# Transposes of the expert stage: from VectorE's 32x32 blocks to TensorE

### What is the reference?

```python
def expert_block(args):            # one block of rows of one expert
    xblk, e = args
    g, u = jnp.split(xblk @ w_gu[e], 2, axis=-1)   # (rows,1024) @ (1024, 2*3584)
    return (jax.nn.silu(g) * u) @ w_dn[e]          # (rows,3584) @ (3584,1024)
```

### Which lines change?

The 32x32 transposes of VectorE go. TensorE transposes each group's `hse` against the identity, three 128x128 blocks, after the first slab of the next group (the last group's after the first down slab); VectorE copies the result from PSUM into `hT`. The next job's gathered rows are transposed by TensorE in eight pieces after the seventh down slab, and ScalarE copies them from PSUM into `xg`. The weights are packed in plain order of channels, the first job's gather reads `ht` contiguously, and a job's rows come in one transfer instead of four. The waits follow.

```diff
-                for c in range(4):
-                    sp.dma_start(xt[32 * c:32 * c + 32, :, :], xs[bass.ds(j, 1), :, 256 * c:256 * c + 256]
-                                 .rearrange("a (g p) n -> (a p) g n", g=TG)).then_inc(x_full, 16)
+                sp.dma_start(xt[0:CAP, :], xs[bass.ds(j, 1), :, :].rearrange("a p n -> (a p) n")).then_inc(x_full, 16)
...
+            def take_rows(j, split=False):
+                for n in range(2):
...
+                    act.activation(xg[:, 4 * n:4 * n + 4, :], pp[n][:, 0:4 * CAP].rearrange("p (a b) -> p a b", b=CAP),
+                                   ACT.Copy).then_inc(e_xg, 1)
...
+                    if u == GU_SLABS + 7:
+                        take_rows(j + 1)
...
+                def keep(q):
+                    dve.wait_ge(e_T, j * GU_GROUPS + (q + 1))
+                    dve.tensor_copy(hT[:, q, :, :], pp[0][:, 0:TG * P].rearrange("p (a b) -> p a b", b=P)).then_inc(e_hT, 1)
...
-                    dve.wait_ge(e_h, j * 2 * GU_GROUPS + (2 * q + 2))
-                    if q == 0:
-                        dve.wait_ge(e_used, j * JOB_SLABS + RAW_E)
-                    dve.transpose(hT[:, q, :, :], hse[:, q % 2, :, :]).then_inc(e_hT, 1)
-                if more:
-                    dve.wait_ge(e_used, j * JOB_SLABS + (RAW_E + GU_SLABS))
-                    dve.wait_ge(x_full, j * 64 + 64)
-                    dve.transpose(xg, xt.rearrange("p g (c k) -> p g k c", k=KT)).then_inc(e_xg, 2)
+                    if q:
+                        keep(q - 1)
+                keep(GU_GROUPS - 1)
...
-                    ins = mm(pp[k // 4][:, CAP * (k % 4):CAP * (k % 4) + CAP], rows_of[n][:, k, :], oh[:, n, :],
+                    ins = mm(pp[k // 4][:, CAP * (k % 4):CAP * (k % 4) + CAP], ht[:, n, P * k:P * k + P], oh[:, n, :],
...
+                def transposes(q):
+                    pe.wait_ge(e_h, j * 2 * GU_GROUPS + (2 * q + 2))
+                    if q:
+                        pe.wait_ge(e_hT, j * GU_GROUPS + q)
+                    for g in range(TG):
+                        ins = pe.transpose(pp[0][:, P * g:P * g + P], hse[:, q % 2, g, :], ident[:])
+                    ins.then_inc(e_T, 1)
...
+                        if s == 0 and q:
+                            transposes(q - 1)
...
+                    if d == 0:
+                        transposes(GU_GROUPS - 1)
+                    if d == 6 and more:
...
+                        pe.wait_ge(x_full, j * 16 + 16)
+                        for k in range(KT):
+                            ins = pe.transpose(pp[k // 4][:, CAP * (k % 4):CAP * (k % 4) + CAP], xt[0:CAP, P * k:P * k + P],
+                                               ident[0:CAP, 0:CAP])
+                        ins.then_inc(e_gath, 1)
```

More of the change, by code:

```diff
@@ L225, in build_program @@
         hfa = view(M, 0, KT, SEQ)
-        xt = view(M, 0, TG, 256)
+        xt = view(M, 0, D)
         ht = view(M, 2048, 2, D)
@@ L238, in build_program @@
         diag = view(M, 6144, 2, P)
-        xg = view(M, 8192, TG, KT, 32)
+        xg = view(M, 8192, KT, CAP)
         hT = view(M, 9216, GU_GROUPS, TG, P)
@@ L309, in build_program @@
         e_used, e_onehot, e_gath, e_xg = sem("e_used"), sem("e_onehot"), sem("e_gath"), sem("e_xg")
-        e_silu, e_h, e_hT = sem("e_silu"), sem("e_h"), sem("e_hT")
+        e_silu, e_h, e_T, e_hT = sem("e_silu"), sem("e_h"), sem("e_T"), sem("e_hT")
         e_yb = sem("e_yb")
@@ L589, in job @@
                     if i == 12 and more:
-                        sp.wait_ge(e_xg, j * 2 + 2)
+                        sp.wait_ge(e_gath, j + 1)
                         rows_of(j + 1)
@@ L926, in _ @@
             act.activation(rt[:, 8:10], rt[:, 10:12], ACT.Exp).then_inc(rt_act, 1)
[L927 to L930, removed]
+            def take_rows(j, split=False):
+                for n in range(2):
+                    if split and n == 0:
+                        act.wait_ge(half_gath, 1)
+                    else:
+                        act.wait_ge(e_gath, j + 1)
+                    act.activation(xg[:, 4 * n:4 * n + 4, :], pp[n][:, 0:4 * CAP].rearrange("p (a b) -> p a b", b=CAP),
+                                   ACT.Copy).then_inc(e_xg, 1)
+            take_rows(0, True)
             act.wait_ge(routed, 1)
@@ L1434, in _, with job @@
             dve.tensor_tensor(og_tok[0], og_tok[0], og_tok[1], ALU.add).then_inc(og_ready, 1)
-            def job(j, more=True):
+            def job(j):
+                def keep(q):
+                    dve.wait_ge(e_T, j * GU_GROUPS + (q + 1))
+                    dve.tensor_copy(hT[:, q, :, :], pp[0][:, 0:TG * P].rearrange("p (a b) -> p a b", b=P)).then_inc(e_hT, 1)
                 for q in range(GU_GROUPS):
@@ L1443, in job @@
                     dve.tensor_tensor(hse[:, q % 2, 2, :], tge[:, q % 2, 2, :], T[q % 2][:, P:256], ALU.mult).then_inc(e_h, 1)
-                    dve.wait_ge(e_h, j * 2 * GU_GROUPS + (2 * q + 2))
-                    if q == 0:
-                        dve.wait_ge(e_used, j * JOB_SLABS + RAW_E)
-                    dve.transpose(hT[:, q, :, :], hse[:, q % 2, :, :]).then_inc(e_hT, 1)
-                if more:
-                    dve.wait_ge(e_used, j * JOB_SLABS + (RAW_E + GU_SLABS))
-                    dve.wait_ge(x_full, j * 64 + 64)
-                    dve.transpose(xg, xt.rearrange("p g (c k) -> p g k c", k=KT)).then_inc(e_xg, 2)
+                    if q:
+                        keep(q - 1)
+                keep(GU_GROUPS - 1)
             with dve.Fori(0, last) as j:
                 job(j)
-            job(last, False)
+            job(last)
             for n in range(2):
@@ L1842, in _ @@
             pe.wait_ge(e_onehot, 1)
-            rows_of = [ht[:, n, :].rearrange("p (c k) -> p k c", k=KT) for n in range(2)]
             for k in range(KT):
                 for n in range(2):
-                    ins = mm(pp[k // 4][:, CAP * (k % 4):CAP * (k % 4) + CAP], rows_of[n][:, k, :], oh[:, n, :],
+                    ins = mm(pp[k // 4][:, CAP * (k % 4):CAP * (k % 4) + CAP], ht[:, n, P * k:P * k + P], oh[:, n, :],
                              start=(n == 0), stop=(n == 1))
@@ L1850, in _, with job @@
             ins.then_inc(e_gath, 1)
-            def job(j, first=False):
+            def job(j, first=False, more=True):
                 def products(i, x, banks, first, last):
@@ L1870, in job @@
                             pe.wait_ge(e_xg, 2)
-                        products(4 * q + s, lambda k, g: xg[:, g, 2 * s + k, :], (S[q % 2], T[q % 2]), s == 0, s == 3)
+                        products(4 * q + s, lambda k, g: xg[:, 2 * s + k, 32 * g:32 * g + 32], (S[q % 2], T[q % 2]), s == 0, s == 3)
+                        if s == 0 and q:
+                            transposes(q - 1)
                         if first and s == 2 and q in (3, 5):
@@ L1884, in job @@
                              O, d == 0, d == DN_SLABS - 1)
+                    if d == 0:
+                        transposes(GU_GROUPS - 1)
+                    if d == 6 and more:
+                        if first:
+                            pe.wait_ge(og_copied, 2)
+                        pe.wait_ge(e_hT, j * GU_GROUPS + GU_GROUPS)
+                        pe.wait_ge(x_full, j * 16 + 16)
[3 more added lines that the diff above has]
+                        ins.then_inc(e_gath, 1)
             for j in range(MIN_JOBS - 2):
@@ L1891, in _ @@
                 job(j)
-            job(last)
+            job(last, more=False)
             pe.wait_ge(e_yb, last * 2 + 4)
@@ L1991, in _pack_experts @@
     for e in range(NE):
-        g = gu[e].reshape(P, KT, 2, GU_GROUPS, 4, P).swapaxes(0, 1).reshape(4, 2, P, 2, GU_GROUPS, 4, P)
+        g = gu[e].reshape(4, 2, P, 2, GU_GROUPS, 4, P)
         out[e, :GU_SLABS] = g.transpose(4, 0, 2, 1, 5, 3, 6).reshape(GU_SLABS, P, 2, 4, 256)
-        d = dn[e].reshape(GU_GROUPS, 4, 4, 32, D).swapaxes(1, 2).reshape(DN_SLABS, 2, P, 4, 256)
-        out[e, GU_SLABS:] = d.transpose(0, 2, 1, 3, 4)
+        out[e, GU_SLABS:] = dn[e].reshape(DN_SLABS, 2, P, 4, 256).transpose(0, 2, 1, 3, 4)
     return out.reshape(NE * JOB_SLABS, P, 2048)
```

### What did one profiled run look like?

One profiled execution on the slowest core, in us unless ns is written; L12 is line 12 of the kernel. 1 busy time (PEld: TensorE's weight loads), 2 busy tenths in 40 slices (PEclk: granted clock), 3 DMA queues, 4 the chain that ended last, 5 costly groups with the idle time before them and its releaser, 6 DMA issues.

```text
span 2257.4 us, 54833 instructions
## 1 busy us (share of the span) xinstructions
PE 2197.7 (97%) x24306; PEld 1618.5 (72%) x24306; DVE 767.2 (34%) x1573; ACT 546.3 (24%) x1056; POOL 50.3 (2%) x63
## 2 busy tenths in 40 slices
PE   7999999999999999998999999999999999999999
PEld 4777877778688888867898996566666666666656
DVE  4465255444644233456737642000001010101012
ACT  4244344323422222224535440000000000000001
POOL 0000010000020000000001000000000000000000
PEclk8999999999999999979999989999999999999999
DMA  6333233235482333433234578999999999999993
GB/s 255 131 113 131 85 112 148 96 122 205 168 284 99 102 110 118 163 131 113 101 110 136 168 313 315 414 405 416 407 415 405 413 405 410 411 410 410 419 400 160
DMA packets 88535, 548.92 MB, mean 243 GB/s; under 512 B 10592, under 2 KB 16480, under 8 KB 28288
## 3 DMA queue, kind: packets, MB, share of 16 engines
q1 hardware_dynamic: 55232, 352.68, 40.3%
q10 hardware_dynamic: 28912, 178.14, 19.7%
q0 software_dynamic: 4176, 14.81, 2.0%
HBM read 529.08 MB, written 16.52 MB: 242 GB/s over the span
## 4 chain that ended last, share of the span: by engine, by line
PE 85%; DVE 6%; DMA 3%; ACT 3%; issue 2%; ACTq 0%; SPq 0%; DVEq 0%
PE S L1859 15%; PE O L1859 13%; PE pp L1490 9%; PE pp L1492 9%; PE pp L1491 9%; PE T L1859 8%; PE S L1490 2%; PE S L1492 2%; PE T L1492 2%; PE T L1490 2%; PE S L1491 2%; PE T L1491 2%; DVE wsp L1002 2%; PE T L1673 1%; PE O L1660 1%
## 5 line engine op out<-in xcount | busy, mean ns | idle before, releaser
L1859 PE MATMUL S<-slabs,M 128*32 128x256 f32 x7168 | 469.8, 380 | 4.7 <-DMA slabs<-in_w_moe 4.7
L1002 DVE TENSOR_TENSOR wsp<-raw,wsp 128x1024 fp32r<-128x1024 f32 (+3 forms) x248 | 263.3, 1083 | 305.2 <-ACT wsp L667 298.8
L1859 PEld LDWEIGHTS S<-slabs,M 128*32 128x32 f32 x7168 | 231.4, 110 | 161.7 <-DMA slabs<-in_w_moe 7.0
L1490 PE MATMUL pp<-hx,wsp 128*128 128x512 f32 (+1 forms) x800 | 283.3, 354 | 18.8 <-DVE M L1230 4.7
L1859 PE MATMUL O<-slabs,M 128*32 128x256 f32 x5376 | 291.5, 379 | 0.0
L1440 DVE TENSOR_TENSOR M<-M,S 128x256 f32<-128x256 f32 x56 | 23.6, 422 | 758.9 <-ACT M L952 758.9
L1492 PE MATMUL pp<-hx,wsp 128*128 128x512 f32 (+1 forms) x800 | 275.9, 345 | 0.0
L1491 PE MATMUL pp<-hx,wsp 128*128 128x512 f32 (+1 forms) x800 | 275.9, 345 | 0.0
L1859 PE MATMUL T<-slabs,M 128*32 128x256 f32 x3584 | 275.6, 380 | 0.0
L1859 PEld LDWEIGHTS O<-slabs,M 128*32 128x32 f32 x5376 | 174.7, 110 | 115.4
L667 ACT ACTIVATE wsp<-raw 128x1024 fp32r<-128x1024 f32 (+3 forms) x248 | 226.2, 936 | 108.2 <-PE T L1492 77.4
(11 more groups left out here) (251 smaller groups left out, 2262.1 us busy)
## 6 DMA issues: line engine op xcount, KB each, us to landing
slabs<-in_w_moe SPq DMA_DIRECT2D x175, 1024.0 KB, 15.8
slabs<-in_w_moe ACTq DMA_DIRECT2D x161, 1024.0 KB, 16.9
raw<-in_w_main SPq DMA_DIRECT2D x84, 1024.0 KB, 5.0
M<-in_w_main SPq DMA_DIRECT2D x25, 1024.0 KB, 9.1
slabs<-in_w_main SPq DMA_DIRECT2D x15, 1024.0 KB, 8.1
raw<-in_w_br SPq DMA_DIRECT2D x24, 512.0 KB, 3.7
xm<-in_w_main SPq DMA_DIRECT2D x8, 1024.0 KB, 4.9
raw<-in_w_dn SPq DMA_DIRECT2D x8, 768.0 KB, 4.1
```

The costliest lines, as they stand in the source:

```text
L1002: dve.tensor_tensor(wsp[:, slot, 1, 0:w], raw[:, rslot, half * w:half * w + w], wsp[:, slot, 0, 0:w], ALU.subtract).then_inc(lo_done, 1)
L1490: mm(dst, w_hi, x_hi, start=first, stop=False)
L1859: ins = mm(banks[g // 2][32 * c:32 * c + 32, 256 * (g % 2):256 * (g % 2) + 256], x(k, g), slab_e[i % RAW_E][:, 1024 * k + 256 * c:1024 * k ...
```

### How long did it take before?

| | before |
|---|---|
| median of 3 runs | 2259.22 us (2255.04 to 2268.66) |
| profiled execution, its time | 2259.22 us |
| profiled execution, its span | 2257.4 us |
| TensorE products busy | 2197.7 us (97%) |
| VectorE busy | 767.2 us (34%) |
| ScalarE busy | 546.3 us (24%) |
| the chain that ended last: TensorE's share | 85% |

### What did the forecast say?

TensorE, busy 100.00 of every 100 us in a stream without holes, was taken to set the expert stage's pace. Group transposes, row transposes and the quicker gather gave 2259 + 34 + 8 - 2 = 2299 us, range 2282 to 2312 us.

### What happened to the run time?

The kernel now needs 1.6% more time.

The changed kernel took 2295.44 us (median of 4 runs, 2287.82 to 2300.41), beside 2261.2 us for the kernel before (4 runs, 2255.04 to 2268.66): the ratio is 1.0164, with a 95% interval of 1.0139 to 1.0187. It is slower, by 34 us between the medians and 37 us by the ratio. The profiled execution took 2300.03 us, with a span of 2298.2 us.

What follows compares the result with a forecast made beforehand.

Steps and rivals of the forecast that it cites:

- A group of three costs 0.60 us, 34 us in all: Expert stage, TensorE: each group's three transposes cost 0.60 us, array switch and back included; 56 x 0.60 = 34 us.
- Eight transposes of the next job's rows, 1.1 us a job, 8 us: Gathered rows in seven jobs: eight TensorE transposes cost 0.60 + 5 x 0.10 = 1.1 us, together 8 us.
- New waits stay hidden: Expert stage: new waits cost nothing, as transposes come a whole slab, two of 1.30 us, after their group.
- Sparing VectorE its transposes brings nothing: Expert stage: VectorE, busy under 10 us in 100, is off the path; removing its 32x32 transposes brings nothing.
- Nothing waits for the transfers: Expert stage: transfers keep up at 409 GB/s and nothing waits for them; TensorE's only wait is 0.2 us.
- The contiguous gather of the first job's rows, 2 us back: First gather: its 32 passes start over 7.4 us; loading contiguous weights brings some 2 us back.
- The way in which it might have stayed within 1%: Transposes slip in without the 0.41 us gap, about 0.2 us a group: 2272 us; chance within 1% 0.07.

### Why was the prediction right in time and direction, and where its terms missed?

The main cause of the slower kernel is TensorE's added work: the transposes were moved from an engine that is idle nine tenths of the time onto the one engine whose stream has no holes. With unread transposes of the identity added to the kernel before, and VectorE left with all of its own, the expert stage from its first to its last down product grew from 803.2 to 834.9 us; with the whole change it is 835.0 us.

- **A group of three costs 0.60 us, 34 us in all.** It held: 0.61 us in the trace, 56 x 0.61 = 34 us. The forecast had it from one instance of the same sequence in the first job of the kernel before. With each group's transposes issued twice, the stretch between the first and the last down product took 851.3 us, 16.3 us more for 150 more transposes, and that splits it: 0.109 us for each pass, 0.28 us for leaving the column tiles and coming back. The Trainium skill, "TensorEngine Tiling (Array Packing)", section "Key Properties", says that "Changing tiling mode (not just tile) drains the TensorE". The trace agrees: the loads, which otherwise run ahead of the products, stop for 0.41 us ahead of each group. They stop as long ahead of ordinary full-array products that come behind column-tiled ones in the dense layers, and not at all where transposes come behind full-array products: the change of shape stops them, not the transposing.
- **Eight transposes of the next job's rows, 1.1 us a job, 8 us.** A little too much. From the first transpose to the next product it is 0.81 us (1466.91 to 1467.72 us) where a group of three takes 0.48 us (1645.90 to 1646.38 us), so a job pays 0.61 + 0.33 = 0.94 us, and seven jobs 6.6 us. The remainder of the stage says nearly the same: from first to last down product it grew by 31.8 us and got 5.6 us of waits back; less 50 x 0.61 us for its groups, 6.9 us are left.
- **New waits stay hidden.** They did, but for 0.2 us once, at the first group of the first job. With each group's transposes one slab later the stage took 835.0 us once more.
- **Sparing VectorE its transposes brings nothing.** It brought nothing: 834.9 us with its transposes kept, 835.0 us without them.
- **Nothing waits for the transfers.** This step failed. The waits had been read up to 2150 us; behind that, the kernel before lost 5.6 us in its last job to slabs that came late. The time of its slabs from issue to landing had climbed from 9.5 to 24.6 us on the way (medians). A TensorE that draws less (390 to 399 GB/s in the seven stretches from 1460 to 2160 us, instead of 408 to 415) leaves the transfers their lead, and the 5.6 us came back. With TensorE's added work alone the landing time stayed between 9.0 and 10.3 us; with nothing but the gather changed it climbed as before, from 13.6 to 26.0 us.
- **The contiguous gather of the first job's rows, 2 us back.** This size had no working behind it and was too small: 4.1 us came back, from 7.84 to 3.71 us. With only the gather changed it took 3.71 us as well. Behind it another 1.2 us came back, since in the kernel before the first job's first products ran at a lower clock (from the first batch of products on S at 1363.76 us to the second at 1366.32 us it took 2.56 us, where the changed kernel has 1.32).

For the expert stage the terms make 34.2 + 6.6 - 5.6 - 4.1 - 1.2 = 29.9 us; the traces show 30.1 us. The forecast for it had been 40 us. That the median moved by 34 us, nearer to the forecast than the stage did, is no merit of the forecast. What lies ahead of the stage varies: its first gather begins between 1355.9 and 1369.6 us in the traces of the two kernels and the four variants, and the kernel before alone ran from 2248.12 to 2275.91 us in another set of runs. So 2299 us came as close to 2295.44 us as it did by luck, with one term left out and one at less than half; the direction and the main term were right by their mechanism.

The way in which it might have stayed within 1% was that the transposes slip in beside the column-tiled products, at 0.2 us a group. The gap of 0.41 us stood in every group that was looked at, with data to wait for and without.

### What carries over to other kernels?

Work that moves to a faster or more general engine costs its full time if that engine is the one without holes, and here the engine that was busy a tenth of the time had done it for free; the price is read from one instance in the old trace, switch included, before anything is built. Where small operations of another array shape have to go into a stream of column-tiled products, batch them: the third transpose behind a switch costs 0.11 us here, the first 0.39 us with the switch (0.28 + 0.11). And a wait that is not there in the middle of a stage says little about its end: a landing time that climbed steadily told here that the transfers were nearly the limit as well, and so slowing TensorE gave part of its cost back.

### What did the runs show that was not expected?

The transposes' records last 272 ns, but in a row they cost 0.109 us each. The Trainium skill, "TensorE: Matmul & The Clock Gate", Part 4, has about 275 ns for a 128x128 transpose of bf16 in a kernel's context; that agrees with the length of a record here, in float32; one more of them costs less than half of it. The granted clock of the changed kernel was 1.00 from 1371 to 2290 us, with 168 transposes of groups and 56 of rows between the products there.

A weight load of 128x128 in float32 took 334 ns with eight elements from column to column and 192 ns contiguous, and the 32 passes with it 7.84 instead of 3.71 us. After the strided gather the granted clock was low for the first products, 0.64 from 1364 to 1368 us in the kernel before and 0.63 from 1368.5 to 1371 us in the kernel with TensorE's added work alone; after the contiguous one it was 1.00 in the changed kernel. In the six traces the fall goes with the strided gather: in both that have it the clock was 1.00 when it began and 0.50, the lower level, before it was over (from 1361 us in the kernel before, from 1367 us with the added work alone). In the four traces with the contiguous gather it was 1.00 from the gather's start on, also in the two where it had been 0.50 until 1364 and 1366 us, shortly before. Whether the slow pace of the strided passes brings it down or that they go on for longer, no run here tells apart.
